# Pages inside mixer A's projection, own stick-breaking inside mixer B's, and 64 own tokens of each 512

**Profiler page.** The page is one execution under the profiler, slowest core; times in us unless marked ns, Lnnn a source line. Parts: engine busy times, 40 slices in busy tenths (PEclk is TensorE's granted clock), DMA queues, the critical chain, the costliest instruction groups (busy, mean ns, idle before and its releaser), DMA issues. The chain is left out here.

```text
span 957.8 us, 15913 instructions; the slowest of 8 cores (903.5 to 957.8 us)
## 1 busy us (share of the span) xinstructions
PE 767.1 (80%) x6413; PEld 597.8 (62%) x6413; DVE 492.8 (51%) x729; ACT 364.8 (38%) x699; POOL 227.4 (24%) x220
## 2 busy tenths in 40 slices
PE   2697578987797577887778379999999995996787
PEld 1696477876694233433334378888888872454787
DVE  5472643233312445565658457664444424885773
ACT  5361212212110333454446366444444431342663
POOL 0000000000001413333330033454455433660000
PEclk9899689988899677998889699999999997898899
DMA  6756445543611975455550774533335108641841
GB/s 182 176 132 32 89 99 110 108 37 81 149 66 44 296 286 177 157 196 173 180 177 2 233 192 121 62 93 78 72 39 107 39 22 273 224 173 31 290 154 46
DMA packets 59513, 124.50 MB, mean 130 GB/s; under 512 B 4776, under 2 KB 29096, under 8 KB 58672
## 3 DMA queue, kind: packets, MB, share of 16 engines
q1 hardware_dynamic: 50224, 89.93, 37.7%
q0 software_dynamic: 9216, 33.56, 10.4%
HBM read 112.40 MB, written 20.49 MB: 139 GB/s over the span
## 5 line engine op out<-in xcount | busy, mean ns | idle before, releaser
L666 PE MATMUL proj_G<-proj_hi,proj_w_hi 128*128 128x256 f32 (+1 forms) x640 | 192.3, 301 | 19.7 <-DVE proj_w_lo L357 15.4
L666 PE MATMUL proj_G<-proj_hi,proj_w_lo 128*128 128x256 f32 (+1 forms) x640 | 187.4, 293 | 0.0
L666 PE MATMUL proj_G<-proj_lo,proj_w_hi 128*128 128x256 f32 (+1 forms) x640 | 187.1, 292 | 0.0
L666 PEld LDWEIGHTS proj_G<-proj_hi,proj_w_hi 128*128 128x128 f32 x640 | 129.0, 202 | 23.7 <-issue 14.3
L666 PEld LDWEIGHTS proj_G<-proj_hi,proj_w_lo 128*128 128x128 f32 x640 | 129.3, 202 | 0.9
L666 PEld LDWEIGHTS proj_G<-proj_lo,proj_w_hi 128*128 128x128 f32 x640 | 128.7, 201 | 0.0
L666 PE MATMUL proj_G<-proj_w_hi,proj_hi 128*128 128x512 f32 (+1 forms) x272 | 107.7, 396 | 0.0
L666 PE MATMUL proj_G<-proj_w_hi,proj_lo 128*128 128x512 f32 (+1 forms) x272 | 107.3, 394 | 0.0
L666 PE MATMUL proj_G<-proj_w_lo,proj_hi 128*128 128x512 f32 (+1 forms) x272 | 107.2, 394 | 0.0
L886 POOL DMA_INDIRECT sb_kv<-in_cache_kv,sb_rows x64 | 64.5, 1008 | 117.0 <-PE sb_OS L1125 88.8
L322 POOL COPY own_T<-kT 128x128 f32<-128x128 f32 x16 | 13.6, 849 | 278.0 <-ACT kT L557 277.4
(11 more groups left out here) (220 smaller groups left out, 1507.0 us busy)
## 6 DMA issues: line engine op xcount, KB each, us to landing
proj_w_in<-in_w_in SPq DMA_DIRECT2D x64, 256.0 KB, 6.2
proj_x<-in_x_keys SPq DMA_DIRECT2D x14, 1024.0 KB, 13.0
scratch_v<-v_out SPq DMA_DIRECT2D x32, 256.0 KB, 6.0
sb_v<-scratch_v SPq DMA_DIRECT2D x4, 1024.0 KB, 10.8
dil_v<-scratch_v SPq DMA_DIRECT2D x4, 1024.0 KB, 15.4
merge_w_in<-in_w_out SPq DMA_DIRECT2D x8, 512.0 KB, 5.9
merge_w_in<-in_w_ple_gate SPq DMA_DIRECT2D x8, 512.0 KB, 4.7
out_k_win_kept<-in_cache_k_win SPq DMA_DIRECT2D x7, 512.0 KB, 14.2
```

The lines of the kernel that those rows point to most:

```text
L666: mm = nc.tensor.matmul(out, lhs, rhs, start=(k == 0 and p == 0), stop=(k == KC - 1 and p == 2))
```

**Old kernel.**

| what | value |
|---|---|
| timed: median of 3 runs (lowest to highest) | 986.76 us (981.19 to 995.57) |
| profiled execution: span of its slowest core, core 7 | 957.8 us |
| spans of the 8 cores in it | 903.5 to 957.8 us |
| TensorE busy, matmuls | 767.1 us, 80% of the span |
| VectorE busy | 492.8 us, 51% |
| ScalarE busy | 364.8 us, 38% |
| GpSimd busy | 227.4 us, 24% |
| moved by DMA | 124.50 MB, 130 GB/s on average |
| mean granted TensorE clock, core 7 | 0.900 |

**Task.**

```python
q_sb, k_sb, v_sb, z_sb, q_dl, k_dl, v_dl, z_dl = split(rmsnorm(x) @ w_in, 8)   # 8 heads of 64 each
# mixer A: stick-breaking, strictly causal, all earlier keys
z = q_sb @ k_sb.T / 8 + bias
log_1m = where(mask, log_sigmoid(-z), 0)
rest = cumsum(log_1m, reverse=True) - log_1m
o_sb = where(mask, exp(log_sigmoid(z) + rest), 0) @ v_sb      # samples: keys from the pages, then the new tokens
# mixer B: per-head RMSNorm and partial rotary on q and k; softmax over the keys
# of (window, dilation) (128, 1), (512, 4), (2048, 16), combined by their denominators
y = concat(rmsnorm(o_sb) * silu(z_sb), rmsnorm(o_dl) * silu(z_dl))
x = x + y @ w_out
x = x + sigmoid(x @ w_ple_gate) * (p @ w_ple)
# also returned: new keys and values of both mixers, and the window cache moved by 4 rows
```

**Modification.**

`project` becomes `project_a` and `project_b`; `stick_breaking` goes. The pages, now 16 steps of 4 pages, go between the units of mixer A's projection, one in three slots. The own stick-breaking, now 32 steps (2 groups of 4 heads x 16 tiles of 128 keys, with keys on the partitions and up to 256 queries in the row), goes between the units of mixer B's; it takes its running sums by matmuls. A core owns 64 tokens of each 512: every second of the last 128, after a shift of the stream by core. Mixer B then needs 3 tiles of 128 keys of each 512 tokens, so it projects 1536 tokens and not 2048, with tokens on the partitions; norm and rotary run on ScalarE, VectorE and GpSimd, and the result is transposed. Mixer A's keys and values and mixer B's keys go through device memory. The window cache is copied in the dilated stage. Inputs lie so that each partition's part is contiguous.

```diff
--- before.py
+++ after.py
+GROUPS = 4
+SPAN = SEQ // GROUPS
+GQ = SPAN // CORES
+OWN = GROUPS * GQ
+OWN_FROM = SPAN - P
 NO = OWN + DEC_S
+BLK = 256
+NB_A = SEQ // BLK
+KT = 3
+KTILES = GROUPS * KT
+NB_B = KTILES * P // BLK
+OQ = 16
 C = H * DEC_S
...
-def project(nc, t, half, kept):
...
+def project_a(nc, t, kept):
...
+            UNITS.append(("s", 1, 0))
+        UNITS += [("v", i, u) for u in range(PER)]
     NU = len(UNITS)
+    RING = 3
...
+    SLOT = []
+    for u in range(NU):
+        SLOT += [(u, 0), (u, 1)] if UNITS[u][0] == "v" else [(u, 1)]
+    def slot(u):
+        return SLOT.index((u, 1))
+    NC = P // C
+    NP = PAGES // NC
+    NEW_AT = slot(k_unit(1, PAIRS - 1) + 1)
+    PAGE_FROM = NEW_AT + 3
+    OFF, NEW, OUT_S, NEW_T = 64, 96, 128, 160
+    def page_event(j):
+        return (j - PAGE_FROM) // 3, (j - PAGE_FROM) % 3
...
+                sp.dma_start(t["kA"][i - 1, e], kst[:, n, :, :]).then_inc(k_stored[n], 16)
...
+            def gather(s):
+                if s >= 2:
+                    pool.wait_ge(av_done, s - 1)
+                for c in range(NC):
+                    at = PAGES - 1 - NC * s - c
+                    pool.indirect_dma_start(kv[:, s % 2, c, :], None, t["cache_kv"],
+                                            bass.IndirectOffsetOnAxis(ap=rows[:, at:at + 1], axis=0)).then_inc(kv_loaded[s % 2], 16)
...
+            def score(s):
+                if s > 0:
+                    pe.wait_ge(arg_done, s)
+                pe.wait_ge(kv_loaded[s % 2], 16 * NC * (s // 2 + 1))
+                for pr in range(PAIRS):
+                    for c in range(NC):
+                        mm = nc.tensor.matmul(Z[c * C:(c + 1) * C, 0:PAGE], qs[:, pr, :],
+                                              kv[:, s % 2, c, pr * PAGE:(pr + 1) * PAGE], start=(pr == 0),
+                                              stop=(pr == PAIRS - 1), skip_group_check=True)
...
+            def weigh(s):
+                pe.wait_ge(copied, s + 1)
...
+                for c in range(NC):
+                    mm = nc.tensor.matmul(OS[c * C:(c + 1) * C, :], aT[:, c * C:(c + 1) * C], kv[:, s % 2, c, W:2 * W],
+                                          start=(s == 0 and c > 0), stop=(s == NP - 1), skip_group_check=True)
                 mm.then_inc(av_done, 1)
+            def in_slot(j):
+                s, r = page_event(j)
+                if j == NEW_AT:
+                    score_new()
+                if j == NEW_AT + 4:
+                    turn_new_tokens()
+                if r == 0 and 0 <= s <= NP:
+                    if s > 0:
+                        turn(s - 1)
+                    if s < NP:
+                        score(s)
+                if r == 1 and 1 <= s <= NP:
+                    weigh(s - 1)
+                if r == 2 and 0 <= s < NP:
+                    offset(s)
...
+            first_ms()
+            for u in range(NU):
+                unit(u)
+                if ahead(u, 1):
+                    x_ms(ahead(u, 1))
+                in_slot(slot(u))
...
-def stick_breaking(nc, t, kept):
...
+def project_b(nc, t, kept):
...
+    UNITS = [("q", 0), ("q", 1), ("q", -1), ("z", 0), ("z", 1), ("tq", 0), ("z", 2), ("tq", 1), ("z", 3), ("tq", -1), ("k", -1),
+             ("k", 0), ("k", 1), ("tk", -1), ("v", -1), ("tk", 0), ("v", 0), ("tk", 1), ("v", 1)]
+    for n in range(PER, KTILES, PER):
+        UNITS += [("k", n), ("k", n + 1), ("v", n), ("tk", n), ("v", n + 1), ("tk", n + 1)]
+    NU = len(UNITS)
+    RING = 2
...
+    SB = [(e, kt) for e in range(2) for kt in reversed(range(TILES))]
+    NSB = len(SB)
+    RING_KV = 3
+    RING_E = 3
...
+    EARLY = 2
+    LONG = [u for u in range(NU) if kind_of(u)[0] != "t"]
+    places = [-1] * EARLY + LONG[0:NSB + 2 - EARLY]
+    def steps_after(u):
+        return [n for n in range(NSB + 2) if places[n] == u]
...
+            def cut(n):
+                q = slice(q0_of(n), OWN)
+                dve.wait_ge(exp_done, n + 1)
+                e = E[:, n % RING_E, :, q]
+                nc.vector.tensor_scalar(e, e, BIG, None, ALU.min).then_inc(cut_done, 1)
+            def softplus(n):
+                q = slice(q0_of(n), OWN)
+                dve.wait_ge(ln_done, n + 1)
+                e = E[:, n % RING_E, :, q]
+                nc.vector.tensor_tensor(e, Z[:, n % 2, :, q], e, ALU.max).then_inc(sp_done, 1)
+            def split(n):
+                q = slice(q0_of(n), OWN)
+                e = E[:, n % RING_E, :, q]
+                dve.wait_ge(sp_done, n + 1)
+                if n > 0:
+                    dve.wait_ge(summed, n)
+                nc.vector.tensor_copy(s_hi[:, :, q], e).then_inc(s_hi_done, 1)
+                dve.wait_ge(s_hi_done, n + 1)
+                nc.vector.tensor_tensor(s_lo[:, :, q], e, s_hi[:, :, q].bitcast(F32), ALU.subtract).then_inc(s_lo_done, 1)
+            def earlier_sums(n):
+                if first(n):
+                    return
+                q = slice(seen(n), OWN)
+                dve.wait_ge(summed, n)
+                nc.vector.tensor_copy(c_hi[:, q], S[:, q]).then_inc(c_hi_done, 1)
+                dve.wait_ge(c_hi_done, c_steps(n))
+                nc.vector.scalar_tensor_tensor(out=c_mix[:, q], in0=c_hi[:, q].bitcast(F32), scalar=odd[:, 0:1], in1=S[:, q],
+                                               op0=ALU.mult, op1=ALU.subtract).then_inc(c_done, 1)
+            def step_begin(n):
+                if n < NSB:
+                    cut(n)
+            def step_end(n):
+                if n < NSB:
+                    earlier_sums(n)
+                    softplus(n)
+                    split(n)
...
+            def exp(n):
+                q = slice(q0_of(n), OWN)
+                act.wait_ge(scored, n + 1)
+                if n >= RING_E:
+                    act.wait_ge(av_done, n - RING_E + 1)
+                elif n == RING_E - 1:
+                    act.wait_ge(consts_done, 8)
+                nc.scalar.activation(E[:, n % RING_E, :, q], Z[:, n % 2, :, q], ACT.Exp).then_inc(exp_done, 1)
+            def ln(n):
+                q = slice(q0_of(n), OWN)
+                act.wait_ge(cut_done, n + 1)
+                e = E[:, n % RING_E, :, q]
+                nc.scalar.activation(e, e, ACT.Ln, bias=1.0).then_inc(ln_done, 1)
+            def weights(n):
+                q = slice(q0_of(n), OWN)
+                act.wait_ge(summed, n + 1)
+                nc.scalar.activation(E[:, n % RING_E, :, q], Z[:, n % 2, :, q], ACT.Exp).then_inc(a_done, 1)
...
+            def score(n):
+                e, kt = SB[n]
+                b, r, q = n % 2, group_of(n) % RING_KV, slice(q0_of(n), OWN)
+                pe.wait_ge(kv_loaded[r], 32 * (group_of(n) // RING_KV + 1))
+                if n >= 2:
+                    pe.wait_ge(a_done, n - 1)
+                else:
+                    pe.wait_ge(consts_done, 8)
+                for h in range(2):
+                    out = Z[:, b, 2 * h:2 * h + 2, q]
+                    heads = b_mix[:, 4 * e + 2 * h:4 * e + 2 * h + 2].unsqueeze(2)
+                    nc.tensor.matmul(out, strip_r[:, 0, :], heads.to_broadcast([P, 2, OWN - q0_of(n)]), start=True, stop=False,
+                                     skip_group_check=True)
+                    if diagonal(n):
+                        nc.tensor.matmul(Z[:, b, 2 * h:2 * h + 2, q0_of(n):q0_of(n) + GQ], ident_r[:, :],
+                                         later_r[:, :].unsqueeze(1).to_broadcast([P, 2, GQ]), start=False, stop=False,
+                                         skip_group_check=True)
+                for i in range(2):
+                    for h in range(2):
+                        rows = slice(h * DH, (h + 1) * DH)
+                        mm = nc.tensor.matmul(Z[:, b, 2 * h + i, q], kA[rows, r, i, kt % 2 * P:(kt % 2 + 1) * P], qA[rows, 2 * e + i, q],
+                                              start=False, stop=True, skip_group_check=True)
+                mm.then_inc(scored, 1)
+            def sums(n):
+                b, q = n % 2, slice(q0_of(n), OWN)
+                pe.wait_ge(s_lo_done, n + 1)
+                for s in (s_hi, s_lo):
+                    for h in range(2):
+                        mm = nc.tensor.matmul(Z[:, b, 2 * h:2 * h + 2, q], upto_r[:, :], s[:, 2 * h:2 * h + 2, q], start=False, stop=False,
+                                              skip_group_check=True)
+                if not first(n):
+                    pe.wait_ge(c_done, c_steps(n))
+                    for x in range(4):
+                        mm = nc.tensor.matmul(Z[:, b, x, seen(n):OWN], strip_r[:, x, :], c_mix[:, seen(n):OWN], start=False, stop=True,
+                                              skip_group_check=True)
+                if SB[n][1] > 0:
+                    for x in range(4):
+                        mm = nc.tensor.matmul(S[32 * x:32 * x + 32, q], minus[:, :], E[:, n % RING_E, x, q], start=first(n), stop=False,
+                                              skip_group_check=True)
```

(135 more changed lines are left out.)

1934 lines of the change are left out of this document (1013 added, 921 removed).

**After the run.** Run time went down by 3.8%.

The kernel after takes 949.85 us, the median of 5 runs (939.54 to 994.83). The kernel before, run beside it, takes 984.74 us (977.69 to 995.57, 5 runs). In one of the runs after, the 994.83 us, the cores of one die had a granted clock of 0.81 to 0.82, where those of the other runs had 0.85 to 0.91; the ratio is of the runs without such a die. It is 0.962, with a 95% interval from 0.951 to 0.973: faster, by 3.8%. 949.85 us is 82 us above the forecast of 868 us, and outside its range.

A forecast was written before the change was run, and what follows sets the result against it. TensorE was taken to bound both projections, stick-breaking being a stage of chained waits. 958 - 213 + 27 - 50 + 95 + 15 + 10 = 842 us of span, 868 us timed, between 825 and 930.

The forecast's parts named there:

- Stick-breaking is a chained stage, 213 us go: Stick-breaking stage: its waits are chained, TensorE busy 156.95 of 200 us; removing it with half the gap ahead saves about 213 us.
- 27 us for the pages in mixer A, part of them in the idle 55 us: Mixer A's projection: page matmuls partly fill TensorE's 55 us wait behind x; gathers run beside x's loads; 27 us added.
- The forecast's rival: Own and page steps: TensorE stands at nearly all 32 and 16 for ScalarE and VectorE, about 1020 us; chance of slower 0.06.
- 8 of 37 units of mixer B go, 50 us: Mixer B's projection: 8 of about 37 equal units fall away with unneeded keys, 50 us at 6.2 us each.
- 95 us of own steps and 15 us of waits: Mixer B's projection: own stick-breaking adds 95 us of TensorE, and waits that a unit doesn't hide perhaps 15 us more.
- 10 us more in the dilated stage: Dilated stage: it now loads its keys and copies the cache, 10 us more than its 85.
- The ratio of timed to profiled, 1.03: Whole kernel: timed median to profiled span, 986.76 to 957.8, used to turn 842 us of span into 868 us.

**Why the kernel became faster, and why by less than a third of the forecast.**

The forecast was 868 us, between 825 and 930. Measured was 949.85 against 984.74.

**The main cause.** A stage of 226 us on the slowest core went, and 206 us of it came back in the stages that took over its work: 106 in mixer A's projection, 88 in mixer B's, 12 in the dilated stage. The largest part of what the forecast lacked is the turnaround of the two page buffers, the time from a buffer's last reader until its next data is there. With the same gathers and the same instructions, but TensorE waiting for no gathered data after the first, mixer A's stage fell from 412 to 342 us on the slowest core and from 415 to 320 on core 0, and the kernel to 871.1 us. With keys and values gathered separately, so that the keys' half is refilled right after the score and not after the weighing, and everything computed, the kernel took 899.95 us, beside 965.1 for the kernel before on the same chip.

**"Stick-breaking is a chained stage, 213 us go": right for the slowest core.** 226 us went; the forecast had counted the half of the gap ahead of the stage, and not the 13 us behind it. But only 185 to 188 us were there on cores 0 to 3. The difference came with the gathers: with 8 gathers instead of 64 the old stage took 167 to 174 us on every core, 51 to 58 us less on cores 4 to 7 and 16 to 21 less on cores 0 to 3. The forecast took the slowest core's row as the kernel's. The two dies' medians went from 922 and 952 us to 931 and 933: in the profiled executions the gain came from the slower die, and the other one gained nothing.

**"27 us for the pages in mixer A, part of them in the idle 55 us": this step failed.** It was +106. The 27 was worked out from no row, and the turnaround of the page buffers, 70 us of the 106, was no term of the sum at all. The parts of the 106, found by leaving out one thing after the other, on the slowest core of each kernel: the projection alone became 53 us shorter (306 to 253); the page steps, with their data already there, cost 70; the gathers' traffic 19; the turnaround 70. The first three make +36, near the forecast.

Even there the picture was off: the idle 55 us were not filled by page work: with no page in the stage TensorE waited 0.9 us there. x landed sooner, in 7.2 us and not in 14.7, probably because each partition's part now lies in a row. The forecast counted 40 us of page matmuls, and the steps cost 70. On one core, TensorE's busy time rose with them by 58.5 us (222.1 to 280.6) and its idle time by 11.5. The scores took 19.0 us and the weighing 17.1, near the 18.3 and 15.4 counted; the small matmuls took 18 us and not 6. Ahead of the turned weights TensorE waited 12.0 us for ScalarE's exp.

The forecast's rival, with 48 stops of 3.5 us (168 us, which on its own sum makes 1010 of span or 1040 timed, not 1020), knew only waits for ScalarE and VectorE, and the long one was for DMA: four issues of 1.2 us and the landing make 11.8 us from a free buffer to its data, while TensorE had work for 6 us between the weighing and the next score. It waited 65.4 us in 14 waits, and worked more slowly behind them: 0.88 of the clock was granted over the stage, 0.96 to 0.97 where the waits were taken out. The page scores, which come right behind, took 28.3 us and not 19.0. The trace of the kernel before had a sign of it, though not on core 7: in the old stage TensorE waited 12.1 to 15.5 us for gathered pages on cores 0 to 3, while the forecast's rows were all of core 7.

The Trainium skill, "DMA: Bandwidth & Descriptors", section "Anatomy of one DMA", gives 2.0 us and the bytes at 436 GB/s for a DMA that GpSimd issues. For the four taken as one, 2 MB, that is an estimate of 6.8 us; by it the wait would have been about 1 us each. The trace has 11.8 us for the four, and the measurement decides.

**"8 of 37 units of mixer B go, 50 us": half of it.** With the own steps left out mixer B took 234 us, before 260. TensorE's busy time went down by 44 us (235.7 to 191.3), near the 50 counted. But its idle time rose by 18, from 24.3 to 42.7 us: it waited 18.8 us for VectorE's low part of the weights (14.2 before) and 12.2 us for VectorE to take queries and keys from the result buffer for their norm. One reason why the work fell by less than 50: the 4 new tokens, whose queries and keys before rode along in matmuls of 260 columns, now have matmuls of their own, 72 of 512 columns where there were 24. In the kernel after they take 30.9 us at 430 ns each, no less than those for 128 tokens at 403.

**"95 us of own steps and 15 us of waits": right in its sum, 114, and not in its parts.** Leaving the steps out took 120 us off TensorE's busy time, not 95 (which came from 118 us that should read 117, 157 less the pages' 40), and added 6 us to its idle time. With them TensorE waited 12.0 us for exp, 9.2 for the running sums and 12.7 for the first load of values; but the projection's own waits of 18.8 and 12.2 us, which it has without the steps, are gone. The two errors nearly cancel, which is luck.

**"10 us more in the dilated stage": right**, 12.

**"The ratio of timed to profiled, 1.03": not a property of the kernel.** After, the execution that was profiled took 939.54 us by the timer, with a span of 937.8. Before's profiled execution, with a span of 957.8, was quicker than its timed ones of 978 to 996. So a part of the 35 us gained in the medians isn't in the 20 us between the two profiled spans.

In sum: 79 us too little in mixer A's stage, 28 in mixer B's, 2 in the dilated, and 13 too little taken off with the stage: 842 + 79 + 28 + 2 - 13 = 938 us. The direction was right, the range was not. With keys and values gathered apart, which takes the wait for the turnaround away, the time was inside it, 899.95 us.

What stays open: what ScalarE, VectorE and TensorE lack on cores 4 to 7 while gathers run and the profile shows nothing that they wait for. The runs show that in the old stage it goes when the gathers go; they do not show through what, and in the kernel after the same number of gathers leaves only 0 to 8 us of such time. Open too is whether the layout of x alone brought the 53 us in mixer A's projection; the cache copy, left out of the kernel before, did not (294 us on average and not 300).

**What to carry to other kernels.**

When a load moves from a stage of its own in between other work, set the buffer's turnaround (the issues and the landing, here 11.8 us) against the time from its last reader to its next, slot by slot; an engine's idle share of a stage says nothing of this. A buffer that several steps read in turn is better refilled part by part, each as soon as its own last reader is done: that was worth 53 us in one stage on the slowest core here, and 58 to 90 on the others, with no more memory. And price a stage on every core before taking it out: this one cost 226 us on the core that set the time and 185 on a core that did not, and the metric moved only as far as the slowest core of the new kernel.

**What the hardware showed that was not expected.**

- While gathers issued by GpSimd ran, ScalarE and VectorE of one die stood idle without a wait that the profile shows on their own core: 48 to 61 us for the two on each of cores 4 to 7 before, 0 on cores 0 to 3, in the profiled execution. With 8 gathers in place of 64 it was 9 us or less, and the stage took 167 to 174 us everywhere. On another chip it was cores 0 to 3 that had it, 59 to 66 us each and none on cores 4 to 7, with spans of 979.4 us on core 0 and 921.2 on core 4 (the cache copy left out).
- In mixer A's stage 1 MB of x landed in 14.7 us from rows of 1 KB and in 8.8 us from 8 KB in a row, beside the gathers. The waits behind it went from 53.4 to 1.9 us. The layout may not be the whole of it: in mixer B's stage before, the same rows of 1 KB landed in 9.5 us.
- With 32 columns of weights, 512 matmuls of 128 columns kept TensorE busy for 19.0 us and 256 of 256 columns for 15.4 us, both at a granted clock of 0.96; one took 294 and 381 ns. Right behind waits for DMA, the same 512 took 28.3 us and 392 ns each.
